# Merged loads of queries and keys, and five filling units moved from the recurrence into the attention

**Trace summary.** The page is one execution under the profiler, slowest core; times in us unless marked ns, Lnnn a source line. Parts: engine busy times, 40 slices in busy tenths (PEclk is TensorE's granted clock), DMA queues, the critical chain, the costliest instruction groups (busy, mean ns, idle before and its releaser), DMA issues.

```text
span 2715.8 us, 44912 instructions
## 1 busy us (share of the span) xinstructions
PE 2625.6 (97%) x18504; PEld 2085.4 (77%) x18504; DVE 1674.9 (62%) x2091; ACT 1369.8 (50%) x1800; POOL 501.9 (18%) x454
## 2 busy tenths in 40 slices
PE   9999999889999999988999999999999999999997
PEld 7888888667878788866777777777777777777775
DVE  7211321656655375667667776777667766777788
ACT  3111220675664443324655665566556655666674
POOL 2211120013333143410100110011001100111444
PEclk9999999899999999989999999999999999999999
DMA  7467784786676754446877877788878887878984
GB/s 251 170 196 218 238 269 126 165 279 241 214 250 225 244 167 137 134 193 236 289 290 286 302 287 299 278 302 288 307 270 302 285 307 287 308 280 329 355 323 140
DMA packets 238731, 683.60 MB, mean 252 GB/s; under 512 B 20465, under 2 KB 67064, under 8 KB 233408
## 3 DMA queue, kind: packets, MB, share of 16 engines
q1 hardware_dynamic: 220992, 630.59, 65.2%
q0 software_dynamic: 17536, 50.14, 6.6%
HBM read 576.67 MB, written 103.95 MB: 251 GB/s over the span
## 4 chain that ended last, share of the span: by engine, by line
PE 52%; DVE 1%; POOL 1%; ACT 1%; DMA 0%; issue 0%; ACTq 0%; DVEq 0%; POOLq 0%
PE moe_strip L2560 12%; PE moe_up L2575 4%; PE moe_down L2575 4%; PE moe_up L2576 4%; PE moe_up L2577 4%; PE moe_gate L2575 4%; PE moe_gate L2577 4%; PE moe_down L2577 4%; PE moe_gate L2576 4%; PE moe_down L2576 4%; PE moe_up L2497 1%; PE moe_turn L2533 1%; POOL moe_minus_mean L2379 0%; ACT pieces_high L2683 0%; PE moe_gate L2508 0%
## 5 line engine op out<-in xcount | busy, mean ns | idle before, releaser
L2791 DVE TENSOR_TENSOR pieces_low<-pieces_raw,pieces_high 128x1024 fp32r<-128x1024 f32 x768 | 893.9, 1220 | 348.6 <-PE moe_strip L2560 335.2
L2683 ACT ACTIVATE pieces_high<-pieces_raw 128x1024 fp32r<-128x1024 f32 x768 | 769.3, 1052 | 332.6 <-PE moe_up L2577 196.4
L2560 PE MATMUL moe_strip<-pieces_raw,pieces_xT_p 128*32 128x256 f32 x4096 | 227.9, 380 | 0.5 <-ACT pieces_xT_p L2695 0.5
L2575 PE MATMUL moe_gate<-pieces_high,pieces_xT 128*128 128x512 f32 x512 | 202.4, 395 | 1.8 <-DVE pieces_low L2791 1.1
L2575 PE MATMUL moe_down<-pieces_high,pieces_hdn 128*128 128x512 f32 x512 | 202.8, 396 | 0.2 <-DVE pieces_low L2791 0.2
L2575 PE MATMUL moe_up<-pieces_high,pieces_xT 128*128 128x512 f32 x512 | 202.9, 396 | 0.0
L2560 PEld LDWEIGHTS moe_strip<-pieces_raw,pieces_xT_p 128*32 128x32 f32 x4096 | 129.7, 110 | 93.8 <-issue 10.9
L2577 PE MATMUL moe_gate<-pieces_low,pieces_xT 128*128 128x512 f32 x512 | 199.6, 390 | 0.0
L2576 PE MATMUL moe_up<-pieces_high,pieces_xT 128*128 128x512 f32 x512 | 199.6, 390 | 0.0
L2577 PE MATMUL moe_down<-pieces_low,pieces_hdn 128*128 128x512 f32 x512 | 199.5, 390 | 0.0
L2576 PE MATMUL moe_gate<-pieces_high,pieces_xT 128*128 128x512 f32 x512 | 199.5, 390 | 0.0
(11 more groups left out here) (386 smaller groups left out, 5340.3 us busy)
## 6 DMA issues: line engine op xcount, KB each, us to landing
pieces_raw<-in_w_gate_e SPq DMA_DIRECT2D x128, 1024.0 KB, 5.6
pieces_raw<-in_w_up_e SPq DMA_DIRECT2D x128, 1024.0 KB, 7.2
pieces_raw<-in_w_down_e SPq DMA_DIRECT2D x128, 1024.0 KB, 5.4
bias_fx<-xs SPq DMA_DIRECT2D x40, 1024.0 KB, 5.2
fr_raw<-in_w_in SPq DMA_DIRECT2D x16, 1024.0 KB, 9.1
ws<-fr_late_split SPq DMA_DIRECT2D x32, 512.0 KB, 4.3
bias_fw<-ws SPq DMA_DIRECT2D x32, 512.0 KB, 8.6
mo_gates<-h SPq DMA_DIRECT2D x20, 512.0 KB, 4.4
```

Source lines behind the costliest of these rows:

```text
L2560: last = nc.tensor.matmul(strip_ps[j * CP:(j + 1) * CP, kind, :], x, raw[g % RAW][:, k * D + j * STRIP:k * D + (j + 1) * STRIP], start=sta ...
L2575: nc.tensor.matmul(to[:], x_k[:, kk, 0:CS], hi, start=(kk == 0), stop=False)
L2683: nc.scalar.activation(high[:, g % HI, cols], raw[g % RAW][:, cols], ACT.Copy).then_inc(hi_done, 1)
L2791: nc.vector.tensor_tensor(low[g % RAW][:, cols], raw[g % RAW][:, cols], high[:, g % HI, cols].bitcast(F32), ALU.subtract).then_inc(lo_done, 1)
```

**Timings so far.**

| | us |
|---|---|
| time, median of 3 runs | 2715.78 |
| profiled execution: its own time | 2717.56 |
| profiled execution: span | 2715.8 |
| TensorE busy in the span | 2625.6 (97%) |
| VectorE busy | 1674.9 (62%) |
| ScalarE busy | 1369.8 (50%) |
| GpSimd busy | 501.9 (18%) |
| mean granted clock of TensorE | 0.983 |

**Computes.**

```python
def trunk(x, ...):
    x = layer_norm(x, ln_in_g, ln_in_b)
    h = x @ w_in[l]
    q_na, k_na, v_na, q_hg, z_f, z_b, i_hg, g_hg, gate_na, gate_hg = jnp.split(h, splits, axis=-1)
    a_out = neighbourhood_attention(heads_na(q_na), heads_na(k_na), heads_na(v_na), na_rpb[l])
    a_out = a_out.reshape(B, T, NA_WIDTH) @ w_branch_na[l]
    o_hg = hgrn2_bidirectional(heads_hg(jax.nn.silu(q_hg)), heads_hg(i_hg), heads_hg(z_f), heads_hg(z_b), ...)
    ...
    mix = jax.nn.sigmoid(gate_na) * a_out + jax.nn.sigmoid(gate_hg) * r_out
    ...                     # output projection, norm, router, 16 experts, norm

def neighbourhood_attention(q, k, v, rpb):      # 8 heads of 64
    s = einsum('rqhd,rjkhd->hrqjk', qg, kg) * scale + bias
    p = softmax(s)
    o = einsum('hrqjk,rjkhd->rqhd', p, vg)
```

**Patch.** The two halves of a head's queries are loaded with one transfer, and each half of the keys with one that writes it to both groups of 64 partitions: 6 transfers for a pair of heads in place of 12. The first five of the 40 filling units (tiles 0 to 4 of slab 8) are computed in the attention, a block of three matmuls at the end of each of 7 rounds in 8 (two blocks in the seventh), and moved to memory by VectorE. A PSUM bank for them comes from the scores, which have three in place of four. The filling's first tiles and weight blocks are loaded ahead of the values of pair 1. The recurrence has 31 units in place of 36: two half units less in its beginning, and two less in each head.

```diff
@@ -567,6 +567,10 @@
+EARLY = 5
+EARLY_STEP = 8
 def attention_tiles():
@@ -674,14 +678,14 @@
     for u in range(2):
         head = slice((2 * hp + u) * NA_DIM, (2 * hp + u + 1) * NA_DIM)
-        for half in range(2):
-            part = slice(half * NA_DIM, (half + 1) * NA_DIM)
-            sp.dma_start(q[part, u, :].bitcast(F32), qk[0, half, head, :]).then_inc(done, 16)
-            sp.dma_start(k_hi[part, u, :].bitcast(F32), qk[1, 0, head, :]).then_inc(done, 16)
-            sp.dma_start(k_lo[part, u, :].bitcast(F32), qk[1, 1, head, :]).then_inc(done, 16)
-def stage_attention(nc, ident, h, qk, table, aT, pair, pair_in, h_stored, h_stores, stored, load_filler, load_first_head):
+        sp.dma_start(q[:, u, :].bitcast(F32), qk[0, :, head, :].rearrange("v d t -> d v t")).then_inc(done, 16)
+        for half, k in enumerate((k_hi, k_lo)):
+            sp.dma_start(k[:, u, :].bitcast(F32), qk[1, half, head, :].unsqueeze(1).to_broadcast([NA_DIM, 2, T]))\
+              .then_inc(done, 16)
+def stage_attention(nc, ident, h, qk, table, aT, pair, pair_in, h_stored, h_stores, stored, filling, xs, load_filler,
+                    load_first_head):
@@ -693,9 +697,11 @@
     SLOTS, PSLOTS = 6, 4
-    SBANKS, TBANKS = 4, 3
+    SBANKS, TBANKS = 3, 3
     BANK = 512
     sample_bias, prompt_bias = bias_views(table)
+    fw, fx, fw_in, fx_in, fx_half, f_copied, f_stored = filling
+    assert EARLY * EARLY_STEP <= G // 2
     assert NA_DIM * 2 == P
@@ -709,6 +715,8 @@
         o_ps = s.ps("o", [P, BANK])
+        f_acc = s.ps("facc", [P, SLAB])
+        fout = s.sb("fout", [P, SLAB])
         loaded, v_in = s.sems("loaded", 2), s.sems("v_in", 2)
@@ -752,17 +760,39 @@
                     sp.wait_ge(o_copied, (hp + 1) * PAIRS)
                     sp.dma_start(aT[hp * P:(hp + 1) * P, :], out[:, hp % 2]).then_inc(stored[hp % 2], 16)
-                load_v(0)
-                load_qk(1)
-                load_v(1)
-                for hp in range(2, NA_HEADS // 2):
+                def load_tile(i):
+                    sp.wait_ge(fx_half, 2 * (i - 1))
+                    sp.dma_start(fx[:, i % 2].bitcast(F32), xs[i % NT]).then_inc(fx_in[i % 2], 16)
+                def store_unit(i):
+                    sp.wait_ge(f_copied, i + 1)
+                    sp.dma_start(h[i * P:(i + 1) * P, LATER[0] * SLAB:(LATER[0] + 1) * SLAB], fout[:])\
+                      .then_inc(f_stored[i % 2], 16)
+                def next_pair(hp):
                     sp.wait_ge(pv_done, (hp - 1) * PAIRS)
                     load_qk(hp)
                     load_v(hp)
                     store(hp - 2)
+                load_v(0)
+                load_qk(1)
                 load_filler(sp)
+                load_v(1)
+                load_tile(2)
+                store_unit(0)
+                next_pair(2)
+                load_tile(3)
+                store_unit(1)
+                next_pair(3)
+                load_tile(4)
+                store_unit(2)
+                load_tile(5)
+                store_unit(3)
                 sp.wait_ge(qk_done, (NA_HEADS // 2 - 1) * N)
                 load_first_head(sp)
+                load_tile(6)
+                store_unit(4)
                 for hp in range(NA_HEADS // 2 - 2, NA_HEADS // 2):
                     store(hp)
@@ -771,9 +801,9 @@
                     if hp == 0:
-                        pool.wait_ge(pair_in, 16 * 12)
+                        pool.wait_ge(pair_in, 16 * 6)
                     else:
-                        pool.wait_ge(loaded[w], 16 * 12 * ((hp + 1) // 2))
+                        pool.wait_ge(loaded[w], 16 * 6 * ((hp + 1) // 2))
                     if hp >= 2:
@@ -786,9 +816,9 @@
                     if g == 0:
-                        pe.wait_ge(pair_in, 16 * 12)
+                        pe.wait_ge(pair_in, 16 * 6)
                     if g % N == 0 and hp >= 1:
-                        pe.wait_ge(loaded[w], 16 * 12 * ((hp + 1) // 2))
+                        pe.wait_ge(loaded[w], 16 * 6 * ((hp + 1) // 2))
                     if g >= SBANKS:
@@ -824,6 +854,21 @@
+                def fill(i, c):
+                    if c == 0:
+                        pe.wait_ge(fx_in[i % 2], 16 * (i // 2) + 16)
+                        if i >= 1:
+                            pe.wait_ge(f_copied, i)
+                    if i == 0:
+                        pe.wait_ge(fw_in[c], 16)
+                    hi, lo = fw[:, c, 0], fw[:, c, 1]
+                    nc.tensor.matmul(f_acc[:], fx[:, i % 2, 0, c, :], hi, start=(c == 0), stop=False)
+                    nc.tensor.matmul(f_acc[:], fx[:, i % 2, 0, c, :], lo, start=False, stop=False)
+                    last = nc.tensor.matmul(f_acc[:], fx[:, i % 2, 1, c, :], hi, start=False, stop=(c == KD - 1))
+                    if c % 4 == 3:
+                        last.then_inc(fx_half, 1)
                 for j in range(G // 2 + 3):
@@ -832,6 +877,11 @@
                             turn(2 * (j - 2) + u)
                     if j >= 3:
                         values(j - 3)
+                    i, step = divmod(j, EARLY_STEP)
+                    if i < EARLY and step < KD - 1:
+                        fill(i, step)
+                        if step == KD - 2:
+                            fill(i, KD - 1)
             @block.vector
             def _(dve):
@@ -876,9 +926,18 @@
+                def evict(i):
+                    dve.wait_ge(fx_half, 2 * i + 2)
+                    if i >= 1:
+                        dve.wait_ge(f_stored[(i - 1) % 2], 16 * ((i + 1) // 2))
+                    nc.vector.tensor_copy(fout[:], f_acc[:]).then_inc(f_copied, 1)
                 for j in range(G // 2 + 4):
                         bias(2 * j)
+                    if j >= EARLY_STEP and j % EARLY_STEP == 0:
+                        evict(j // EARLY_STEP - 1)
                     if j >= 4:
@@ -917,8 +976,8 @@
 TAIL = 4
-FIRST_HALVES = 8
-HALVES_AT = {"pairs": (1, 2, 2, 2, 2, 2, 1, 1), "turned": 1, "added": 2}
+FIRST_HALVES = 6
+HALVES_AT = {"pairs": (1, 2, 2, 2, 2, 1, 1, 1), "turned": 1, "added": 1}
@@ -984,12 +1043,12 @@
             points += [(hd, name) for name in ("turned", "added") for _ in range(HALVES_AT[name])]
-        assert len(points) == 2 * HERE
+        assert len(points) == 2 * (HERE - EARLY)
             n = max((n + 1 for n, other in enumerate(points) if other == point), default=len(points))
-            return n // 2
+            return EARLY + n // 2
@@ -1091,8 +1150,8 @@
                     store_unit(i)
-                    if 1 <= i <= 4:
-                        load_head(1, (i - 1,))
+                    if 1 <= i - EARLY <= 4:
+                        load_head(1, (i - EARLY - 1,))
                 store_head(HG_HEADS - 1)
@@ -1140,7 +1199,7 @@
                         return
-                    i, half = divmod(done[0], 2)
+                    i, half = divmod(done[0] + 2 * EARLY, 2)
                     done[0] += 1
@@ -1226,8 +1285,8 @@
                         last.then_inc(ds_mm, 1)
-                        if n in (NR - 1, 2 * NG - 1):
-                            fill((hd, "added"))
+                        if n == NR - 1:
+                            fill_all((hd, "added"))
                     pe.wait_ge(a_placed, (hd + 1) * (PG + 1))
@@ -1248,7 +1307,7 @@
             def _(act):
-                taken = [0]
+                taken = [EARLY]
@@ -1357,7 +1416,7 @@
                     scale_gates(0, 0, d)
-                evict(2)
+                evict(EARLY + 1)
                 take_level(0, 0)
...
```

More of the change, by code:

```diff
@@ L1074, in _ @@
                 heads_begin = {units_until((hd - 1, "added")): hd for hd in range(1, HG_HEADS)}
-                for i in range(HERE):
+                for i in range(EARLY, HERE):
                     if i in heads_begin:
@@ L3042, in load_first_head @@
                   .then_inc(head_in[2], 16)
-            stage_attention(nc, ident, h, qk, table, aT, pair, pair_in, h_stored, h_stores, aT_stored, load_filler, load_first_head)
+            stage_attention(nc, ident, h, qk, table, aT, pair, pair_in, h_stored, h_stores, aT_stored, filling, xs, load_filler,
+                            load_first_head)
             pairs.close()
```

**After the run.** The edit cost 0.92% of the run time.

The changed kernel takes 2743.1 us (median of 4 runs, 2739.59 to 2743.97) against 2715.72 us before: a ratio of 1.0092, 95% interval 1.0077 to 1.0108, so 27 us slower. The profiled execution has a span of 2740.5 us and a mean granted clock of 0.982.

A forecast was written before the change was run, and what follows sets the result against it. TensorE was taken as close to full in the attention, held up mostly by loads, and as bounding the recurrence. Attention 22 + 2 + 18 - 15 - 6 = 21 us longer, recurrence 15 shorter: 2722 us, between 2707 and 2735.

The forecast's parts named there:

- The merged loads: Attention: loads run at 408 in place of 217 GB/s; three later waits vanish, 15 us, and slow matmuls behind them, 6 us.
- The wait in the first round: Attention, round 0: TensorE waits for the first tile and weight block and goes on near 494, adding 22 us.
- a cold clock: Attention, after the first round's wait: TensorE's lower clock at the start adds 2 us.
- The price of the products in the rounds: Attention: 40 triples of products at 0.70 us each, with some 0.25 us idle in a round, add 18 us.
- What the recurrence gives back: Recurrence: five units of 24 products, 28 us, leave it, and 15 us of that is won.
- the unit taken ahead of it: Recurrence, ahead of head 0's third round of pairs: taking this unit only lengthens TensorE's 5.5 us wait for VectorE.
- what was taken behind the additions to the states: Recurrence: four halves taken behind "added" hid VectorE's states, so perhaps half of them is won.
- The way to a faster kernel: Attention and recurrence: fill products take only TensorE's idle time and 22 us come back, then about 2707 us.
- The banks: Attention: three score banks should not bind; no time was added for them.

**Why the prediction was wrong.**

**The outcome.** The kernel became 27 us slower (2743.1 against 2715.7 us; 24.7 in the profiled executions). The main cause is that five filling units were taken from a place where TensorE's time cost almost nothing, and put where it costs all of it, behind data that wasn't there yet. In the traces, the recurrence begins at 568.8 us with merged loads alone, and in the changed kernel at 619.3. Of these 50.5 us, 23.6 are one wait in the first round of the attention. The other 26.9 are what the units cost there; their 120 matmuls at 0.227 us are 27.2. The merged loads had won 21.7 us, and the recurrence gave back 3.7. The sum is 50.5 - 21.7 - 3.7 = 25.1 us, and 0.4 us are won behind the recurrence.

**The wait in the first round: right.** It was forecast that the first round would stand until about 494 us, since the first filling tile and weight block lie in the queue behind the values and the second pair's queries and keys. TensorE went on at 495.75, after 23.6 us. With the filling's data queued ahead of them, 16.4 us of it vanished, and the kernel took 2726.1 us. The 2 us that the forecast added for a cold clock were not there: by estimate from the granted clock (busy time times its missing share) the half clock cost the attention 2.9 us in the changed kernel and 4.3 with merged loads alone, which starts at the half clock as well.

**The merged loads: right.** They were to load at the rate of loads into all 128 partitions and to end three waits (15 us) and some 6 us of slow matmuls behind them. Merging alone made the kernel 20.8 us faster, with 21.7 us won in the attention. The loads ran at 415 to 428 GB/s in place of 217. With the split loads put back into the changed kernel, the first round waited 32.1 in place of 23.6 us.

This agrees with the Trainium skill, page "SBUF — State Buffer", section "Door 1: The DMA port swizzle (why `[64,N]` ≈ `[32,N]`)": partitions 0 to 63 reach 8 of the 16 ports by which a transfer enters SBUF, about 218 GB/s at most, 64 to 127 the other 8, and all 128 reach all, 436. Its section "Can I just issue two DMAs to hit both halves?" says that only one transfer across all partitions reaches every port. Here 12 queued transfers, three to one half of the partitions and three to the other in turn, stayed at 216 to 218 GB/s.

**The price of the products in the rounds: the step that failed first.** The forecast took 0.70 us for a block of three matmuls and subtracted 0.25 us for each round, for time that TensorE idles, 18 us in all. They cost 26.9 us. A round grew from 2.45 to 3.13 us, as much as three steps of 0.227 us. The 0.25 us of idle time were not there: the profile before has TensorE busy for 4.88 of 5.00 us from 510 to 515 us, which leaves 0.06 us for a round. The short delays that the rounds do have stayed: the values follow the turning after 0.43 us, and the next work follows the values after 0.80 us, before as with the filling at the round's end (0.43 and 0.81). With 110 of the 120 matmuls left out, the attention was 22.3 us shorter at equal waits, 0.20 us each of 0.227, and some 2.4 us more by estimate, as it then worked longer at the half clock. VectorE and ScalarE now wait about 1 us in a round for TensorE: it is TensorE that paces the rounds.

**What the recurrence gives back: the step that failed most.** Of 28 us the forecast took 15. It was 3.7. From its first matmul to the end of its long wait for VectorE the recurrence takes 44.7 to 45.0 us in all eight kernels, whatever TensorE has to fill it with: the wait grew from 5.5 to 9.9 us, and the unit taken ahead of it gave nothing. This the forecast had seen. It had set perhaps half of what was taken behind the additions to the states as won, and part of the rest as lost. Of the other four units, 21.8 us of matmuls, the rest of the recurrence became 3.7 us shorter. New waits there: 6.1 us ahead of the outputs' matmuls, where the second half unit behind the additions had stood, and where TensorE went on 0.1 us after VectorE's last state (716.72 and 716.83 us); 7.5 us more for the filling's tiles and weight blocks; 0.9 us more for VectorE. Some 3.6 us are not found in any wait; 1.6 of them may be the half clock, which by the same estimate as above cost 7.5 us there in place of 5.9. With merged loads alone and 10 of 12 matmuls of each half left out at the same points, but all loads as before, 22.7 us of matmuls gave 9.5 us of the recurrence and 7.4 us of the kernel. The other 13.2 us went to the chain of the other engines: 4.5 in the first 45 us, and 8.4 as waits for VectorE and ahead of the outputs. So more than half is lost to the chain, the steps that VectorE, ScalarE and GpSimd take one after the other while TensorE has less to fill them with, even when the data is there. That the rest of the loss in the changed kernel comes from data that is too late for the new order is read from its waits and not shown by a run of its own, and how much each single point gave wasn't tried.

**The sum.** 18 us should have been 26.9, and 15 should have been 3.7: together 20 us more than the forecast of 2722, which is the measured 2743 within 1 us, as the smaller misses nearly cancel (the first wait 1.6 us longer, no 2 us for the clock). Either miss alone would have left the time below 2735. The way to a faster kernel that the forecast had named, filling that costs only idle time and 22 us given back, failed at both ends.

**The banks: right.** With merged loads alone, three score banks took 2695.15 us and four 2695.85.

**What to carry to other kernels.**

Filling is paid by the place where it stands: before it is moved, ask at both places what the engine would do without it, and how long the same stretch lasts; a busy share of 97% in the old place (70.4 of 72.7 us of one head before) doesn't say that its time would come back. In a queue that one engine issues in order, data for the first new instruction has to stand ahead of the bulk that is only needed ten rounds later (moving it ahead won 17.0 us here), or the engine stands with all of its later work ready. And try the parts of a change one by one: the merged loads alone, 2695.85 us, were hidden in a kernel that was slower than the one before.

**What the runs showed of the hardware.**

Loads of rows of 5 KB into 64 partitions ran at 216 to 218 GB/s, and stretches with loads into 128 partitions at 393 to 428, with the DMA engines' share near 1 in both (1.02 beside 217 as beside 428): the share does not tell how many bytes flow. A source that is read twice into two groups of partitions (a broadcast in the access pattern) reached the full rate as well.

The granted clock of TensorE was 0.50, its lower level of 1.2 GHz, in the stretches from 475 to 495 us in which it stood idle, still 0.50 from 495 to 500 us with work again, and 0.84 from 500 to 505.
